# Another order of dense jobs and fillings from the gated tiles to the recurrence, and five smaller moves

**Trace summary.** The page is one execution under the profiler, slowest core; times in us unless marked ns, Lnnn a source line. Parts: engine busy times, 40 slices in busy tenths (PEclk is TensorE's granted clock), DMA queues, the critical chain, the costliest instruction groups (busy, mean ns, idle before and its releaser), DMA issues.

```text
span 4812.1 us, 39586 instructions
## 1 busy us (share of the span) xinstructions
PE 4635.5 (96%) x16572; PEld 2303.9 (48%) x16572; DVE 2067.7 (43%) x2485; ACT 1006.8 (21%) x1349; POOL 3.9 (0%) x7
## 2 busy tenths in 40 slices
PE   7999999999999999999999999999999999999998
PEld 3456666443444444554555554444444444444444
DVE  3555555134333466643444433513643254333412
ACT  3145555111111100001333322322310010000000
POOL 0000000000000000000000000000000000000000
PEclk9999999998999999999999999999999999999999
DMA  6100000222231522221111011112131121111211
GB/s 251 69 26 10 10 7 9 104 79 79 90 105 64 200 103 101 105 93 61 36 39 36 28 35 40 40 44 75 46 131 42 40 105 53 44 44 44 77 44 55
DMA packets 106813, 320.29 MB, mean 67 GB/s; under 512 B 26085, under 2 KB 44261, under 8 KB 99082
## 3 DMA queue, kind: packets, MB, share of 16 engines
q1 hardware_dynamic: 89708, 306.22, 18.0%
q10 hardware_dynamic: 16928, 11.54, 0.7%
HBM read 257.36 MB, written 60.36 MB: 66 GB/s over the span
## 4 chain that ended last, share of the span: by engine, by line
PE 68%; DVE 7%; issue 1%; DMA 1%; ACT 1%; DVEq 0%; SPq 0%; ACTq 0%
PE late_dense L122 31%; PE late_four L3315 10%; PE late_two L3315 5%; PE late_four L3545 3%; PE late_four L1431 3%; PE late_four L2371 2%; PE late_four L1620 2%; PE late_dense L3545 1%; PE late_two L1700 1%; PE late_two L1708 1%; PE late_four L1448 1%; PE late_four L1443 1%; PE late_two L3545 1%; PE late_two L1637 1%; DVE arena L2607 1%
## 5 line engine op out<-in xcount | busy, mean ns | idle before, releaser
L122 PE MATMUL late_dense<-arena 128*128 128x512 f32 x4008 | 1778.9, 601 | 10.1 <-ACT arena L135 7.6
L122 PEld LDWEIGHTS late_dense<-arena 128*128 128x128 f32 x4008 | 765.5, 193 | 950.6 <-issue 944.1
L3315 PE MATMUL late_four<-arena 128*128 128x512 f32 x1160 | 504.5, 592 | 0.0
L135 ACT ACTIVATE arena<-late_dense 128x512 f32<-128x512 f32 x198 | 118.1, 597 | 1172.9 <-PE late_dense L122 1151.4
L3315 PEld LDWEIGHTS late_four<-arena 128*128 128x128 f32 x1160 | 220.4, 190 | 277.4 <-issue 273.8
L122 PE MATMUL attn_dense<-arena 128*128 128x512 f32 x640 | 281.3, 597 | 4.4 <-ACT arena L637 2.1
L3315 PE MATMUL late_two<-arena 128*128 128x512 f32 x576 | 253.4, 592 | 0.0
L3364 DVE TENSOR_TENSOR arena<-late_four,arena 128x512 f32<-128x512 f32 x145 | 98.6, 689 | 298.9 <-PE late_four L3315 294.4
L839 PE MATMUL attn_dense<-matrices,arena 128*128 128x128 f32 x1280 | 188.3, 283 | 17.5 <-ACT arena L885 15.8
L122 PEld LDWEIGHTS attn_dense<-arena 128*128 128x128 f32 x640 | 121.0, 191 | 158.9 <-issue 153.2
L1431 PE MATMUL late_four<-arena 128*128 128x512 f32 x384 | 169.7, 595 | 9.3 <-DVE arena L1465 3.2
(11 more groups left out here) (389 smaller groups left out, 4672.7 us busy)
## 6 DMA issues: line engine op xcount, KB each, us to landing
arena<-in_ada_w SPq DMA_DIRECT2D x12, 2048.0 KB, 7.8
arena<-in_w_ffn_in SPq DMA_DIRECT2D x44, 512.0 KB, 4.1
arena<-in_hy_tables SPq DMA_DIRECT2D x16, 1280.0 KB, 6.1
arena<-in_hy_w_in SPq DMA_DIRECT2D x32, 512.0 KB, 3.3
spectrum<-arena SPq DMA_DIRECT2D x8, 2048.0 KB, 8.4
arena<-spectrum SPq DMA_DIRECT2D x8, 2048.0 KB, 12.8
arena<-in_w_gates SPq DMA_DIRECT2D x32, 512.0 KB, 3.3
spill<-arena SPq DMA_DIRECT2D x26, 512.0 KB, 4.4
```

Source lines behind the costliest of these rows:

```text
L122: mm = pe.matmul(self.ps[:, n % SEG], self.wbuf[:, slot, k], job.rhs[:, k, cols], start=(job.first and k == 0), stop=(job.last and k == kt ...
L135: act.activation(job.out[:, cols], self.ps[:, n % SEG], job.func, scale=job.scale, bias=job.bias).then_inc(self.emptied[n % SEG], 1)
L3315: mm = pe.matmul(product_bank(M, name, i), left[:, k], right[:, k], start=(k == 0), stop=(k == 3))
```

**Starting point.**

- time, median of 3 runs: 4819.48 us (4815.41 to 4824.1)
- span of the profiled execution: 4812.1 us
- TensorE busy: 4635.5 us (96%)
- VectorE busy: 2067.7 us (43%)
- ScalarE busy: 1006.8 us (21%)
- dense matmuls of the late stages (L122): 1778.9 us, x4008
- products of the gated tiles (L2371): 100.0 us, x1024
- chain that ended last: TensorE 68%, VectorE 7%

**Task.**

```python
xn = rmsnorm(h, norm_mix_w); proj = xn @ w_in          # split into 15 parts
# four heads (hgrn2) and four heads of half the key width (gla), chunkwise:
o_intra = einsum(scores, v); o_inter = einsum(q * exp(bcum), state)
new_state = state * exp(b_last) + einsum(k * exp(b_last - bcum), v)
o = rmsnorm(o, norm_w) * silu(g)
log_a = log_sigmoid(gate_lr @ gate_w + gate_b) / 16    # gla: the low-rank gate
# ssd branch: states per chunk with decays, gated norm; y * silu(z)
# rg-lru branch: u = causal conv; r, i = sigmoid(u @ wa), sigmoid(u @ wx)
a = exp(-8 * r * softplus(-lam)); h = scan(a, sqrt(1 - a*a) * (i * u)); h * gelu(gate)
```

**Patch.** The job `low` moves ahead of the gate of the third tile; `gf0` and `gf1` move ahead of the queries, keys and values of tiles 4 and 5. Fillings of tiles 3 to 5 are spread otherwise (78 halves in the six tiles before and after), with new ones at level 0 and at a tile's end. The logarithms of tile 0 run before four evictions. The mean of a norm and the rest of it are two functions; in tile 5 the two heads' norms stand at levels 4 and 6. In the state space loop every round has a filling after the widened rows; the recurrence begins with 6 halves instead of 8. The matrices `lru_w` are loaded two jobs of the list earlier. VectorE computes the rates of recurrence tiles 1 and 2 before the group norms.

```diff
+            if h == 3:
+                add("low", A["w_low"], xn, self.low)
             into_ring(f"hg{h - 1}", w["hg"][h - 1], ACT.Copy)
-        add("low", A["w_low"], xn, self.low)
...
-        # order: gq0 gk0 gf0 gv0 gv1 hg3 gf1 gq1 gk1 gv2 gv3
+        # order: gf0 gq0 gk0 gv0 gv1 gf1 hg3 gq1 gk1 gv2 gv3
+        low_gate(0)
+        last_inputs(0)
+        low_gate(1)
         into_ring("hg3", w["hg"][3], ACT.Copy)
+        last_inputs(1)
...
-    return {"v": 2, 1: 1, 2: 1, 3: 1, 4: 1, 5: 1, 6: 1, 7: 3, "k": 1, "u": 1, "o": 1}
+    if g == 3:
+        return {"v": 2, 0: 2, 1: 1, 2: 1, 3: 1, 4: 1, 5: 1, 6: 1, 7: 2, "k": 2, "u": 1, "o": 1}
+    return {"v": 1, 0: 1, 1: 1, 2: 1, 3: 1, 4: 1, 5: 1, 6: 1, 7: g - 3, "k": 1, "u": 1, "o": 1, "end": 5 - g}
...
-        if i == dense.at["z3"] + dense.slots:
+        if i == dense.at["z1"] + dense.slots:
             sp.wait_ge(M.widened, 4)
             sp.dma_start(M.masks.rearrange("p a b -> p (a b)"), A["lru_w"]).then_inc(M.wa_in, 16)
...
+    M.dense.multiply(pe, fill.get("end", 0))
...
         if g and level == 3:
+            norm_mean_dve(dve, M, g - 1)
+        if g == 5 and level in (4, 6):
+            norm_dve(dve, M, g - 1, level // 2 - 2)
+        elif 0 < g < 5 and level == 5:
             norm_dve(dve, M, g - 1, 0)
-        if g and level == 5:
-            norm_dve(dve, M, g - 1, 1)
...
         mm.then_inc(M.widened, 1)
-        dense.multiply(pe, 1 if m in (1, 2) else 0)
+        dense.multiply(pe, 1)
...
+    norm_mean_dve(dve, M, 5)
     norm_dve(dve, M, 5, 0)
     conv(4)
     norm_dve(dve, M, 5, 1)
...
-    dense.multiply(pe, 8)
+    dense.multiply(pe, 6)
     gates(0)
...
     scan(0)
+    rates(1)
     group_norm(0)
-    rates(1)
     inputs(1)
     scan(1)
+    rates(2)
     group_norm(1)
...
+                prepare_act(act, M, 0)
                 M.dense.evict(act, 4)
-                prepare_act(act, M, 0)
```

More of the change, by code:

```diff
@@ L2168, in __init__, with low_gate, last_inputs @@
             gate(2 * h - 1)
+            if h == 3:
+                add("low", A["w_low"], xn, self.low)
             into_ring(f"hg{h - 1}", w["hg"][h - 1], ACT.Copy)
-        add("low", A["w_low"], xn, self.low)
         low_here = [(self.dense.emptied[b], self.dense.evicted_at("low")) for b in range(SEG)]
         low = self.low.unsqueeze(1)
[L2173 to L2178, removed]
-        into_ring("hg3", w["hg"][3], ACT.Copy)
[L2180 to L2185, removed]
+        def low_gate(m):
+            add(f"gf{m}", A["gla_gate_w"][:, m:m + 1], low, tiles[4 + m].f, ACT.Identity, bias=small[:, 4 + m:5 + m],
+                after=(self.summed, 3 + m), needs=low_here)
+        def last_inputs(m):
+            add(f"gq{m}", w["gq"][m], xn, tiles[4 + m].q, scale=64 ** -0.5, after=(self.factored, 16 * (3 + m)))
+            add(f"gk{m}", w["gk"][m], xn, tiles[4 + m].k, after=(self.factored, 16 * (3 + m)))
+            turned = (self.ab_filled, use["v", 3 + m, m] + 1)
+            for h in range(2):
+                add(f"gv{2 * m + h}", w["gv"][2 * m + h], xn, tiles[4 + m].raws[h], after=turned)
+        low_gate(0)
+        last_inputs(0)
+        low_gate(1)
+        into_ring("hg3", w["hg"][3], ACT.Copy)
+        last_inputs(1)
         gate(6)
@@ L2454, in gated_act @@
             evict(act, fill["o"])
+    evict(act, fill.get("end", 0))
 def prepare_act(act, M, g):
@@ L2594, in decays_dve, with norm_mean_dve, norm_dve @@
     ins.then_inc(M.summed, 1)
[L2597 to L2613, removed]
+def norm_mean_dve(dve, M, g):
+    for h in range(M.tiles[g].H):
+        dve.wait_ge(M.ab_filled, M.use["n", g, h] + 1)
+        dve.tensor_scalar(M.square[:, h], M.ab, 1.0 / KEY, EPS, ALU.mult, ALU.add).then_inc(M.ab_read, 1)
+def norm_dve(dve, M, g, h):
+    t, n = M.tiles[g], M.before[g] + h
+    name = t.names[h]
+    dve.wait_ge(M.rooted, n + 1)
+    dve.reciprocal(M.square[:, h], M.square[:, h]).then_inc(M.inverted, 1)
+    dve.wait_ge(M.inverted, n + 1)
+    dve.scalar_tensor_tensor(t.outs[h], t.outs[h], t.weight, M.square[:, h], ALU.mult, ALU.mult).then_inc(M.weighted, 1)
+    dve.wait_ge(M.weighted, n + 1)
+    dve.wait_ge(M.gate_silued, n + 1)
+    M.free(dve.tensor_tensor(t.outs[h], t.outs[h], M.ring_row(name), ALU.mult), name)
 def causal_conv(dve, out, raw, tap, step, n):
@@ L2781, in ssd_act @@
         act.activation(M.decay, M.ab, ACT.Exp).then_inc(M.wide_exped, 1)
-        dense.evict(act, 1 if m in (1, 2) else 0)
-        dense.evict(act, 1)
+        dense.evict(act, 2)
         for e in range(2):
@@ L2934, in group_root @@
         act.activation(M.rows[:, 14 + 2 * q], M.rows[:, 14 + 2 * q], ACT.Sqrt).then_inc(M.sd_rooted, 1)
-    dense.evict(act, 2)
     for t in range(1, 4):
@@ L3029, in lru_dve @@
     scan(0)
+    rates(1)
     group_norm(0)
-    rates(1)
     inputs(1)
     scan(1)
+    rates(2)
     group_norm(1)
[L3035 to L3038, removed]
+    inputs(2)
+    scan(2)
+    rates(3)
+    inputs(3)
+    scan(3)
 MERGED = 6 * DT
```

**Outcome.** Change in run time: -1.4%.

The changed kernel takes 4749.5 us (median of 4, 4748.9 to 4751.5) against 4817.4 us before (median of 4): ratio 0.9862 (0.9848 to 0.9876), some 66 us faster. The profiled execution's span fell from 4812.1 to 4749.7 us.

A forecast was written before the change was run, and what follows sets the result against it. TensorE was taken as the limit, busy 1119.8 of 1170 us around the change. 40 us of idle time plus 6 of half clock less 6 of new waiting gave 40 us off 4819.5: 4780 us, range 4757 to 4803.

The forecast's parts named there:

- new waiting: Fifth tile, one filling instead of three before its keys are turned: some 3 us; about 3 us elsewhere.
- every wait that was named: TensorE's waits: first tile 6.0 us, fourth 8.3, two norms 7.2, recurrence's gates 4.7, evictions 7.6, state space loop about 6.
- clock term: Stretches at half clock, such as 0.50 beside the fourth tile's wait, would run at full clock: 6 us more saved.
- net idle time: Of TensorE's about 50 us idle around the change, 40 would go, against 6 us of new waiting.
- The waits in the state space loop: State space loop: its waits, about 6 us, would be filled.
- The feared case: Thinner filling of tiles five and six opens 10 us waits in every later stage, dropping the clock: about 4835 us; slower 0.03.

The follow-up runs named there:

- order and fillings alone: Changed kernel with early logarithms, split norms, earlier recurrence matrices and rates ahead of norms taken back; new job order and fillings stay: 4781.9 us, ratio 0.9927.
- small moves alone: Kernel before plus early logarithms, norms at levels 4 and 6 and around the convolution, earlier recurrence matrices, rates ahead of group norms; old order and fillings: 4774.9 us, 0.9916.

**Why the prediction was wrong in size.**

The forecast was 4780 us, between 4757 and 4803; the kernel took 4749.5 us, 66 us less than before instead of 40. The sum was 40 us of idle time gone, 6 of half clock, less 6 of new waiting. The direction, the place and every wait that was named were right; the sum was too small in two terms: in the stretch from the gated tiles to the recurrence they measured 44.0 net and 26.0 us, of which some 66 reach the time.

The main cause of the gain: TensorE's waits between the gated tiles and the recurrence are gone, and with them the half clock that followed them. Over the same 4176 matmul records TensorE's idle time fell by 44.0 us (49.5 to 5.5) and its busy time by 26.0 us (1109.8 to 1083.9). That the second part hangs on the waits is shown: with 46 matmuls of no use put into the waits of the kernel before, and no wait made shorter, the same stretch became 27.3 us shorter and the time fell to 0.9945 of before (0.9927 to 0.9963). Up to the state space loop the kernel's own 3032 records then took 783.9 us at a clock of 1.00, as in the changed kernel (783.2) and not as before (804.5 at 0.97). The new mix of dense jobs is not needed for it.

The step that failed is the clock term. The prediction said "with such stretches at full clock I estimate 6 us more", from one window of 0.50 beside one wait, while the waits were 14 and several were followed by such a stretch; it measured 26.0 us. The mean clock was there to be read in the windows of each stage (0.93 to 0.97 in four tiles, 0.92 and 0.98 behind them, against 1.00 in the two tiles without waits). The Trainium skill, page "TensorE: Matmul & The Clock Gate", section "HAM oscillation — how this bites in real kernels", describes groups of matmuls that each start at the low clock because of the wait, there for a transfer, ahead of them; this trace agrees, with 0.50 behind the first tile's wait and 1.00 once the wait was gone or filled.

The second term is the net idle time, 34 us by the prediction (40 gone, 6 of new waiting), 44.0 measured (45.9 gone, 1.9 new). The new waiting was oversized: the thinner filling of the fifth tile did open a wait ahead of the keys' transposes, but of 1.9 us, not 3, at a clock of 1.00, and of the named waits only 0.9 us are left in the stretch and 1.1 us just behind it.

Point by point, told apart by the place of each wait, since no run has one of the small moves by itself: the logarithms ahead of four evictions took the 6.0 us wait of the first tile away, and with the half clock 9.3 us (112.9 to 103.6 us from its transposes to the next tile's). A whole half of a dense job in place of the short gate took the fourth tile's 8.3 us away (119.2 to 108.7 us, with four matmul records, 1.7 us, more of dense work in it). The two norms in separate levels left 0.9 of 7.2 us, and the recurrence's matrices two jobs earlier took all of 4.7 us. The waits in the state space loop, 6.0 us, are filled as said. With the rates ahead of the norms the eviction wait of 5.4 us ahead of the recurrence's third gates is gone, and one of 1.1 us stands behind them. The feared case, a wait of 10 us in every stage behind the thinner fillings, did not occur.

The parts are not independent. The order and fillings alone took 0.9927 of the time before (0.9907 to 0.9948), the small moves alone 0.9916 (0.9898 to 0.9933); in the stretch they save 37.6 and 44.6 us alone, 70.0 us together. The sixth tile's wait of 7.2 us is cut by either, and the clock behind a short wait fell in one execution and not in another: behind the same wait of 2.53 us the same products took 3.68 us in the kernel before and 2.00 us with the small moves alone.

What stays open: how much the clock differs from one execution to the next. The part ahead of the first tile was 5.7 us longer in the profiled execution of the changed kernel, and there too it is the clock: with the same 887 records and 18.2 us of idle time in both, one part of it, which the change does not touch, was busy 370.1 us before and 376.3 after (columns: stretch, us, TensorE's busy us and records, other engines; the third number from the end is its clock).

```profile
1125.20:1513.40 388.20, 370.05 (x887) 162.09 (x888) 131.38 (x157) 56.84 (x86) 0.00 (x0) 0.95 0.27 94
...
1123.76:1518.25 394.49, 376.34 (x887) 164.28 (x888) 131.49 (x157) 56.92 (x86) 0.00 (x0) 0.94 0.26 92
```

Why is not shown. Differences of a few us in busy time between single executions should be read with that in mind; the 26.0 us are well above it.

**What to carry to other kernels.**

A wait of TensorE in an otherwise full stretch can have two prices, its length and the half clock behind it; read the second from the busy time of the same products, or from the granted clock of every stage, not from one window. Here the second was 26.0 us on 44.0 us of idle time. To learn what a stretch's waits cost in clock alone, fill them with matmuls of no use and see how much shorter the stretch gets (27.3 us here): that gives the number without removing a single wait.

**What the runs showed of the hardware.**

The clock also falls with no idle time, behind small products. In the state space loop of the changed kernel, with TensorE busy throughout, products of 8 rows run from 3069.0 us, and the granted clock goes from 0.96 to 0.50 and comes back under dense matmuls:

```profile
3068.00:3072.00 4.00, 4.00 (x59) 3.77 (x59) 1.29 (x2) 1.62 (x2) 0.00 (x0) 0.96 0.66 209
3072.00:3076.00 4.00, 4.00 (x22) 2.18 (x20) 2.16 (x3) 0.86 (x1) 0.00 (x0) 0.50 0.15 57
3076.00:3080.00 4.00, 4.00 (x5) 1.51 (x5) 1.97 (x3) 3.39 (x4) 0.00 (x0) 0.50 0.00 0
...
3084.00:3088.00 4.00, 4.00 (x40) 2.21 (x39) 0.53 (x2) 1.60 (x2) 0.00 (x0) 1.00 0.00 0
```

The first dense half behind them took 9.84 us (16 records), the next one 7.13:

```profile
3076.47 9.84 PE L122 MATMUL late_dense<-arena 128*128 128x512 f32 x16
...
3087.32 7.13 PE L122 MATMUL late_dense<-arena 128*128 128x512 f32 x16
```

The fillings put into this loop took its waits away, not this: the stage stands at a clock of 0.92 before the change, 0.94 after.

```profile
3015.00:3294.00 279.00, 270.88 (x1130) 134.87 (x1130) 97.70 (x113) 72.48 (x85) 0.00 (x0) 0.92 0.12 37
...
2975.00:3258.00 283.00, 282.56 (x1160) 139.29 (x1160) 98.17 (x114) 75.09 (x88) 0.00 (x0) 0.94 0.13 41
```
